# Spreading the expert weight casts of a two-layer diffusion backbone over its stages

**Profiler page.** One profiled execution on the slowest core, in us unless ns is written; L12 is line 12 of the kernel. 1 busy time (PEld: TensorE's weight loads), 2 busy tenths in 40 slices (PEclk: granted clock), 3 DMA queues, 4 the chain that ended last, 5 costly groups with the idle time before them and its releaser, 6 DMA issues.

```text
span 4014.4 us, 58472 instructions; the slowest of 8 cores (3947.0 to 4014.4 us)
## 1 busy us (share of the span) xinstructions
PE 3338.7 (83%) x20731; PEld 1911.6 (48%) x20731; DVE 1630.2 (41%) x3064; ACT 1440.0 (36%) x2214; POOL 450.1 (11%) x458
## 2 busy tenths in 40 slices
PE   3778888873588999768888865399999999999998
PEld 3234333321244554233333322167777777777776
DVE  1443777763243444443777743312222222222222
ACT  1544578771331111443588852211111111111111
POOL 0000101001000000000101102511111111111111
PEclk9789999996799999788999987699999999999999
DMA  8123598999958542242499899431615665444111
GB/s 193 22 41 77 60 107 94 103 110 138 195 69 123 79 77 47 31 68 61 51 122 99 102 114 166 185 116 22 200 33 170 224 205 174 143 140 166 27 28 22
DMA packets 215883, 421.75 MB, mean 105 GB/s; under 512 B 31952, under 2 KB 152272, under 8 KB 207312
## 3 DMA queue, kind: packets, MB, share of 16 engines
q0 software_dynamic: 186432, 347.15, 51.9%
q1 hardware_dynamic: 29168, 70.85, 5.5%
HBM read 833.76 MB, written 192.73 MB: 256 GB/s over the span
## 4 chain that ended last, share of the span: by engine, by line
PE 61%; issue 17%; ACT 8%; DVE 6%; another core or an unknown queue 3%; POOL 2%; DMA 2%; DVEq 0%; ACTq 0%; SPq 0%; POOLq 0%
PE psall L285 61%; DMA xin<-x 2%; ACT pt L824 2%; ACT L824 1%; DVE rec L1478 1%; POOL hs L1816 1%; ACT hTt L827 1%; DVE t L1142 1%; DVE xT L1142 1%; ACT hb L824 1%; ACT tsq L824 0%; ACT rs L824 0%; DVE oe L1145 0%; POOL wsc L1694 0%
## 5 line engine op out<-in xcount | busy, mean ns | idle before, releaser
L285 PE MATMUL psall<-hTt,wb_s 128*128 128x256 bf16 x8096 | 907.6, 273 | 38.3 <-ACT hTt L827 38.3
L285 PEld LDWEIGHTS psall<-hTt,wb_s 128*128 128x128 bf16 x8096 | 790.3, 98 | 159.0 <-issue 41.7
L824 ACT ACTIVATE pt<-psall,rk 128x1024 bf16<-128x1024 f32 (+1 forms) x592 | 620.7, 1091 | 131.7 <-PE psall L285 129.5
L1134 DVE TENSOR_TENSOR aT<-sg,psall 128x256 bf16<-128x256 f32 x506 | 212.9, 421 | 1026.9 <-PE psall L285 1017.5
L824 ACT ACTIVATE sg<-psall 128x256 f32<-128x256 f32 (+1 forms) x524 | 204.2, 390 | 1050.8 <-PE psall L285 1040.2
L285 PE MATMUL psall<-wb_s,aT 128*128 128x512 bf16 x2024 | 459.2, 379 | 0.0
L285 PE MATMUL psall<-hT,wr_s 128*128 128x512 bf16 (+1 forms) x1760 | 355.2, 362 | 95.1 <-DMA wr_s<-ffn_w_down 89.8
L285 PE MATMUL psall<-pt,va 128*128 128x512 bf16 x1168 | 355.4, 385 | 64.0 <-DVE oe L1145 63.6
L285 PE MATMUL psall<-qf,kf 96*128 96x512 bf16 x1168 | 356.1, 385 | 21.2 <-ACT pt L824 15.3
L285 PEld LDWEIGHTS psall<-hT,wr_s 128*128 128x128 bf16 x1760 | 173.0, 99 | 267.8 <-issue 103.6
L285 PEld LDWEIGHTS psall<-wb_s,aT 128*128 128x128 bf16 x2024 | 198.2, 98 | 209.5
(11 more groups left out here) (252 smaller groups left out, 3057.3 us busy)
## 6 DMA issues: line engine op xcount, KB each, us to landing
wsc<-moe_w_gate POOLq DMA_DIRECT2D x40, 1024.0 KB, 67.3
wsc<-moe_w_up POOLq DMA_DIRECT2D x40, 1024.0 KB, 76.9
wsc<-moe_w_down POOLq DMA_DIRECT2D x40, 1024.0 KB, 84.9
wb_s<-wsc SPq DMA_DIRECT2D x5, 3072.0 KB, 18.4
adab<-ada_w POOLq DMA_DIRECT2D x8, 1536.0 KB, 13.4
hs<-zt SPq DMA_DIRECT2D x23, 520.0 KB, 27.2
hld_s<-hs SPq DMA_DIRECT2D x23, 520.0 KB, 3.8
xin<-x SPq DMA_DIRECT2D x16, 512.0 KB, 14.2
```

The source lines that it names most:

```text
L285: return nc.tensor.matmul(o, lhsT=w, rhs=x, start=start, stop=stop)
L824: return nc.scalar.activation(out=o, in_=x, func=f, scale=scale, bias=bias)
L1134: return v.tensor_tensor(out=o, in0=a, in1=b, op=op)
```

**Starting point.**

| what | before |
|---|---|
| median of 3 runs | 4022.11 us |
| profiled execution | 4015.49 us, span 4014.4 us (slowest core) |
| span of the cores | 3947.0 to 4014.4 us |
| PE, DVE, ACT, POOL busy | 83%, 41%, 36%, 11% |
| DMA engines' busy share, 500 to 900 us (attention of layer 0) | 0.86 to 1.04 in each 100 us |
| the same, 2000 to 2400 us (attention of layer 1) | 0.89 to 1.06 |
| granted TensorE clock, 900 to 1000 and 1000 to 1100 us | 0.69, 0.74 |
| the three DMAs of one FFN group, 1270 to 1500 us, issue to landing | 12.8, 19.5, 24.5 us |
| the three of one cast there, issued behind such a group | 33.5, 38.2, 42.3 us |

**Computes.**

```python
for l in range(2):
    last = l == 1
    # x: 2048 latent tokens, ctx: 256 context tokens, width 1024
    cols = adaln(x or ctx, mix_norm_g[l]) @ w_in[l]
    k, v = mla_keys_values(cols, w_ukv[l])               # 8 heads, 2304 keys
    mix = concat(attention(queries(cols, w_uq[l]), k, v),
                 conformer_conv(cols), fourier_mix(cols)) @ w_out[l]
    x = x + gate * mix                                   # ctx too in layer 0
    h = adaln(x, ffn_norm_g[l])
    if l == 0:
        x = x + gate * swiglu(h, ffn_w_gate, ffn_w_up, ffn_w_down)
    else:                                                # top 2 of 8 experts, d_ff 2816
        x = x + gate * moe_swiglu(h, router_w, moe_w_gate, moe_w_up, moe_w_down)
```

**Modification.** The 48 casts are the same and in the same order. In layer 0, two are issued between the `ada_load`s, one after the first convolution step, 17 in the attention, each behind a step of its scores, and ten in the FFN, partly behind other loads than before. In layer 1, four stand in the projection, one in the convolution and 13 in the attention.

```diff
             for k in range(7):
                 po.wait_ge(S["adap"], 0, k)
                 ada_load(0, k + 1, K.adab2, 16, 48, "ada2", (0, k + 1))
+                if k in (1, 3):
+                    cast(1)
                 if k == 4:
                     po.wait_ge(S["pj"], l, nca - 1)
                     p.dma_start(out=K.w_out...)
         else:
-            po.wait_ge(S["pj"], l, calls[(0, 12, 1)])
-            cast(3)
+            for si in range(4):
+                po.wait_ge(S["pj"], l, calls[(si, 6, 0)])
+                cast(1)
             po.wait_ge(S["pj"], l, nca - 1)
             p.dma_start(out=K.w_out...)
         nj = len(conv_jobs(l))
+        po.wait_ge(S["cv"], l, 0, 0)
+        cast(1)
         po.wait_ge(S["cm"], l, nj - 1, 1)
...
         p.dma_start(out=K.w_outa...)
-        cast(19)
+        its = att_iters(l)
+        npace = 13 if last else 17
+        for i in range(npace):
+            po.wait_ge(S["sc"], l, i * (len(its) - 30) // npace)
+            cast(1)
         if last:
             break
-        its = att_iters(l)
...
             if 1 <= jb < 5:
                 po.wait_ge(S["fd"], (jb * 5 - 1) * 8 + 7)
                 ffn_load(jb + 1)
-            if jb <= 3:
-                cast(2 if jb <= 1 else 1)
+            if jb <= 1:
+                cast(1)
             if jb >= 1:
                 for _ in range(2):
                     if adk < 7:
                         po.wait_ge(S["adap"], 1, adk)
                         ada_load(1, adk + 1, ...)
                         adk += 1
+            cast(1)
             if jb == 4:
                 po.wait_ge(S["fd"], (jb * 5 + 4) * 8 + 7)
                 w_in_load(1)
+                cast(2)
```

**Estimate beforehand.** TensorE was taken to bound most stages, with GpSimd's late work stalling it elsewhere. Gains of 80 + 45 + 10 less 5 us took 4022 to 3892 us, with the clock 3885 us; 8 times in 10 between 3845 and 3932 us.

**After the run.** The kernel now needs 2.6% less time.

The kernel after took 4050.4 us in the median of 4 runs (3915.01 to 4187.16) and the kernel before 4019.0 us (4015.68 to 4375.17). In some executions of either kernel the cores of one die showed a lower granted clock and took longer; the medians hold such executions, while the ratios and the times given for the experiments leave them out, and the profiled execution after is one of them on cores 0 to 3, so it is read here on core 4, the slowest core of the profile before, which lies on the other die. The ratio of after to before is 0.9739, with a 95% interval of 0.9715 to 0.9763: 4019 x 0.9739 = 3914 us, some 105 us less. The runs behind it took 3907.49, 3915.01 and 3916.73 us.

A forecast was written before the change was run, and what follows sets the result against it.

The forecast's parts named there:

- GpSimd being late: Where GpSimd, stuck in a row of casts at about 27.5 us each, is late for work that TensorE needs, the change acts.
- The FFN's first weights, 80 us expected: Layer 0, attention to FFN: weights issued near 905 us, landing near 943 us, would save 80 of TensorE's 89.8 us wait.
- The router stage's stall, 45 us expected: Layer 1: 13 casts take 360 us of an attention of over 400 us, freeing GpSimd before its hrow additions: 45 us gained.
- The modulation weights' wait in the FFN, 10 us expected: FFN: a cast less stands ahead of the modulation weights, so their 11.7 us wait should go: 10 us gained.
- A cast ahead of a modulation load in layer 0's convolution, 5 us expected and at most 10: Layer 0's convolution: a cast ahead of a modulation load may cost up to 10 us; 5 us counted as a loss.
- A few us from TensorE's clock near 1000 us: Around 1000 us TensorE's clock may fall less, gaining a few us more.
- casts in the background costing TensorE nothing: In most stages TensorE sets the time, and background casts cost it nothing there.
- the forecast sum of -130 us: Whole kernel: 80 + 45 + 10 - 5 = 130 us gained, from 4022 to 3892 us.
- The time, 3885 us: Whole kernel: 3892 us, with a little from the clock 3885 us; faster by over 2%: 0.93.
- The way to a slower kernel: 18 casts outside the attentions each hold a load and TensorE 18 us: 324 against 135 us, 4211 us; slower by over 2%: 0.02.

**Why the prediction was right, and which of its terms were off.**

**The main cause is the number of casts queued ahead of GpSimd's own next work.** GpSimd issues the casts and the next stage's weights in order on one queue, and a cast takes about 27.5 us of a full queue. 19 of them need 520 us where layer 0's attention lasts 455.5 us, and 20 need more than layer 1's 446.2 us. With 17 and 13, the casts are all but through, and GpSimd is free, when its next work is due: on core 4, the slowest of the profile before, TensorE's 89.8 us wait for the FFN's first weights was gone, its 47.5 us stall in the router stage, where VectorE had waited 44.6 us for GpSimd's additions to free a buffer (0.8 us after), was down to 5.4 us, and 85.0 and 44.5 us went with them. With these two counts issued in a row, the pacing in both attentions removed, the kernel took 3888 to 3893 us; with the old counts paced step by step, its ratio to the kernel before was 1.0009 (0.998 to 1.0038). So the pacing brought nothing that could be measured, and the counts brought it all. Each count works on its own stall: layer 0's alone gave 59 us, layer 1's alone 69 us, in one run each. The prediction put the stalls down to GpSimd being late; that is half of it. With 17 casts in a row and the other casts of layer 0 as before, GpSimd was free 101.67 us early on core 0, and TensorE still waited 36.3 us, because the loads stood behind the casts left in the queue.

The Trainium skill, DMA: Bandwidth & Descriptors, section "SWDGE vs HWDGE vs iDMA", says that a DMA that casts has to be issued from GpSimd and that only one software queue is allocated. On the single queue the traces agree: q0 is the only software queue in them, and the FFN's first weights, issued as the last of the 17 casts was landing, were there after 25.9 us on core 4, while before, behind one more cast, they needed 72.3 us.

Point by point:

- *The FFN's first weights, 80 us expected.* Right: 85.0 us on core 4, and 61.8 to 94.6 us on cores 5 to 7. The price of a cast held as well: on core 4 the 17 casts, issued from 468.58 us, had landed by 928.1 us, 27.0 us each, where 27.5 us were expected.
- *The router stage's stall, 45 us expected.* Right on core 4: 44.5 us, and the additions start when their data come, not when GpSimd is free. Core 6 gained 27.9 us there, and cores 5 and 7, which had no such stall before, nothing.
- *The modulation weights' wait in the FFN, 10 us expected.* The stage is 10.8 us shorter on core 4, but the reason given, one cast less ahead of the load, is not shown. Before, with the same casts ahead, this wait was 11.7 us on core 4 and nothing on cores 3, 6 and 7; with the old counts paced and the FFN's casts as before, core 4 had no such wait either, and its FFN took 589.7 us, as after the change.
- *A cast ahead of a modulation load in layer 0's convolution, 5 us expected and at most 10.* This term was mis-sized: 15.8 us. The load landed after 26.5 us in place of 7.8 us, TensorE waited 12.07 us for it, and its next 62 matmuls took 16.32 us in place of 13.57 us, at a granted clock of 0.81 in place of 1.00. With the two casts moved into the FFN, the stage was back at 109.5 us. The loads follow each other one convolution step apart, some 15 us, so there was no room for the cast, which is some 27 us of a full queue.
- *A few us from TensorE's clock near 1000 us.* Not there. The granted clock did rise, from 0.69 and 0.74 to 0.84 and 0.94 in the stretches from 900 to 1000 and 1000 to 1100 us, but the FFN's 10.8 us are no more than the modulation wait of 11.7 us that went.
- *Not foreseen: 11.5 us in the second attention, and 21.9 to 27.1 us on cores 5 to 7.* The prediction began with casts in the background costing TensorE nothing. Here they did cost: before, TensorE waited 14.5 us, and up to 30.5 us on other cores, for a product with the router's weights. These come over SyncE's queue and landed after 19.8 us on core 4 beside the casts, after 4.1 us in the changed kernel, where the last cast was just landing. It nearly made up for the mis-sized term, so that core 4's -132.6 us meets the forecast sum of -130 us by two errors that cancel, which is luck.
- *The time, 3885 us.* The measured ratio of 0.974 gives 3914 us, inside the range but 29 us above the likeliest case. One step was to let one core stand for the chip: core 4 gained 133 us, cores 5 and 7 only 72 and 62 us, and the last of these four cores is now core 5 at 3892.5 us, so that 122 us reach their common time. Those 3892.5 us are 7 us above the forecast; the other 22 us are not in this profile: in the runs behind the ratio, cores 4 to 7 reached 3877.8 to 3915.7 us and cores 0 to 3 at most 3894.1 us, with a lower granted clock on the former in two of the three runs (0.934 to 0.937, against 0.940 to 0.944). A later run of the same kernel took 3906.53 us with 0.941 to 0.944 everywhere, beside a kernel before that then took 4045 us, so the clock isn't the whole of it, and that remainder stays open.

The way to a slower kernel, that each of 18 casts outside the attentions would hold up a load and TensorE by 18 us, came true on core 4 for one cast only: the one issued ahead of the fifth modulation load, at 15.8 us.

**What to carry to other kernels.**

Measure what one background transfer takes when its queue is full, and put into a stage only as many as the stage's length divided by that, and allow for what is still in the queue when the next stage's loads join it; whether they are issued in a row or one at a time made no difference here that could be counted as a gain. Before a background transfer goes between two small loads, compare the time it takes with the slack of that chain of loads, which was under one cast here. And before adding up the waits of the slowest core, look at the others: the chip gains only what the next-slowest core lets it.

**What the runs showed of the hardware that was not expected.**

When casts stalled GpSimd, its next issue did not come when one place in the queue came free, but about half a us after the end of a whole batch of casts. In the kernel before, the sixth cast's last part, issued at 464.78 us, landed after 163.7 us, at 628.48 us, and the next issue is at 629.03 us; the eighteenth's, issued at 808.19 us, landed at 955.59 us, and the next issue is at 956.10 us. In the changed kernel the same pairs are 711.25 and 711.78 us, 872.10 and 872.63 us. In these four cases the part that landed was the last one that GpSimd had queued, so it was blocked for the whole of it, and on core 4 of the kernel before each stall behind six casts lasted 147 to 165 us. It is not always the last one: with the reduced counts issued in a row, the first stall of 74.49 us ended at 560.18 us, half a us after the third of six casts had landed, at 559.7 us, while the sixth landed at 648.4 us. What decides which landing GpSimd waits for is not shown.

The small load of the router's weights, on SyncE's queue and not on GpSimd's, took 19.8 us on core 4 beside the casts and 4.1 us as the last of them landed; over the eight cores it was 19.8 to 35.8 us before and 2.7 to 11.7 us after. The Trainium skill, DMA: Bandwidth & Descriptors, section "Issuing engines are not separate DMA queues", says that DMAs of all issuing engines share the same 16 DMA engines and interleave; these landings agree.
